# The normalised copy of a core's own tokens, made in fp32 on GpSimd during the attention instead of on VectorE in the last key tiles

### What does this kernel compute?

```python
def rms_norm(x, g):
    xf = x.astype(jnp.float32)
    y = xf * lax.rsqrt(jnp.mean(xf * xf, axis=-1, keepdims=True) + EPS)
    return (y * g.astype(jnp.float32)).astype(x.dtype)

z = rms_norm(x, norm1_g) @ w_in
u, v, c_q, c_kv, k_rope, gate_logits = jnp.split(z, cuts, axis=-1)
y_a = gmlp_branch(u, v, ...)             # own tokens only
y_b = mla_branch(c_q, c_kv, k_rope, ...) # own queries, all 8192 keys of the sequence
gates = jax.nn.sigmoid(gate_logits).reshape(B, S, 2, D)
merged = gates[:, :, 0, :] * y_a + gates[:, :, 1, :] * y_b
x = x + merged @ w_out
x = x + conv_gated_mlp(x, norm2_g, w_up, conv_w, conv_b, w_down)
```

### Which lines change?

The rows of the reciprocal norm of tiles 11 to 15 are stored to memory as one row of 512 each (`xr`), and the VectorE products and their stores are gone from the tiles. From the third head's key generation on, one slice `m` of 40 is handled every second generation, of which there are 16 for each head: the SyncE queue loads the fp32 slice, GpSimd multiplies it by the broadcast row of the norm, in place, and then by the gain to bf16, and the queue stores the product to `xs`. The buffers lie in the query rows of heads 0 and 1, which are no longer read by then.

```diff
+    xf = [a[:, 0:1024].bitcast(F32) for a in (qr_, qx_)]
+    xo = [qr_[:, 1024 + i * 512:1536 + i * 512] for i in range(2)]
+    rxb = qx_[:, 1024:2048].bitcast(F32)
+    XGEN = {24 + 2 * m: m for m in range(40)}
...
 # sp_prog, in the loop of the key tiles
         for t in range(16):
-            if t >= 12:
-                spill(4 * (t - 12))
-                spill(4 * (t - 12) + 1)
             e.wait_ge(a_U, t + 1)
...
-            if t >= 12:
-                spill(4 * (t - 12) + 2)
-                spill(4 * (t - 12) + 3)
+            if t >= 11:
+                if t > 11:
+                    e.wait_ge(d_rx, 16 * (t - 11))
+                e.wait_ge(a_rx, t + 1)
+                e.dma_start(out=xr[t - 11:t - 10, :], in_=rx[t % 2][0:1, :]).then_inc(d_rx, 16)
...
-        for m in range(16, 20):
-            spill(m)
...
 # sp_prog, in the loop of the key generations of heads 1 to 7
             e.wait_ge(d_kx, 128 + 32 * (i + 1))
+            if i == 23:
+                e.wait_ge(p_s, 256)
+                e.wait_ge(d_rx, 16 * 5)
+                load_rxb(0)
+                load_xf(0)
+                load_xf(1)
+            if i - 1 in XGEN:
+                m = XGEN[i - 1]
+                e.wait_ge(a_xn, m + 1)
+                n = XT[m // 8][1]
+                e.dma_start(out=xs[m // 8][:, m % 8 * n:(m % 8 + 1) * n], in_=xo[m % 2][:, 0:n]).then_inc(d_xs[m % 2], 16)
+                if m % 8 == 7 and m < 39:
+                    load_rxb(m // 8 + 1)
+                if m + 2 < 40:
+                    load_xf(m + 2)
...
 # dve_prog
-        def x_norm(m):
...
-                stt(xo[r % 3][:, 0:n], xf[m % 3][:, kk, 0:n], col("n1g", r % 8), rx[(11 + i) % 2][:, 0:n]).then_inc(a_xn, 1)
...
-            if t >= 12:
-                x_norm(4 * (t - 12))
             c_mean(t)
-            if t >= 12:
-                x_norm(4 * (t - 12) + 1)
             kr_scale(t)
             c_norm(t)
-            if t >= 12:
-                x_norm(4 * (t - 12) + 2)
             kr_rope(t)
-            if t >= 12:
-                x_norm(4 * (t - 12) + 3)
         k_norms(14)
-        for m in range(16, 20):
-            x_norm(m)
-        for i, c in enumerate((14, 13, 13)):
-            e.wait_ge(d_xs[i], 16 * c)
+        e.wait_ge(d_rx, 16 * 5)
...
 # pool_prog
         phase_end(e, 1)
+        for m in range(40):
+            n = XT[m // 8][1]
+            e.wait_ge(d_tq, 128 + 16 * (m // 8 + 1))
+            e.wait_ge(d_xf[m % 2], 16 * (m // 2 + 1))
+            if m >= 2:
+                e.wait_ge(d_xs[m % 2], 16 * (m // 2))
+            tt(xf[m % 2][:, 0:n], xf[m % 2][:, 0:n], rxb[:, 0:n], ALU.mult).then_inc(a_xf, 1)
+            e.wait_ge(a_xf, m + 1)
+            tt(xo[m % 2][:, 0:n], xf[m % 2][:, 0:n], col("n1g", m % 8).to_broadcast([128, n]), ALU.mult).then_inc(a_xn, 1)
```

More of the change, by code:

```diff
@@ L113, in build @@
     xs = nc.dram_tensor("xs", [5, 128, 4096], BF16, kind="Internal").ap()
+    xr = nc.dram_tensor("xr", [5, 512], F32, kind="Internal").ap()
     xq3 = xq.rearrange("(k p) t -> p k t", p=128)
@@ L167, in build @@
     wukT = wuq[:, 6144:8192]
-    xo = [wuq[:, 8192 + i * 512:8704 + i * 512] for i in range(2)]
     wuq = k3(wuq[:, 0:6144], 3)
@@ L185, in build @@
     t_ki = cqn[:, 0:4096].bitcast(I32)
-    xf = [k3(cqn[:, i * 2048:(i + 1) * 2048].bitcast(F32), 2) for i in range(3)]
     cqn = k3(cqn, 3)
@@ L194, in build @@
     Tq = cosP
-    xo += [mem.alloc(512, BF16, "slx")]
     mem.free("slx", "wA")
@@ L281, in build @@
     d_tq = sem("d_tq")
-    d_xf = [sem("d_xf%d" % i) for i in range(3)]
-    d_xs = [sem("d_xs%d" % i) for i in range(3)]
+    d_xf = [sem("d_xf%d" % i) for i in range(2)]
+    d_xs = [sem("d_xs%d" % i) for i in range(2)]
+    d_rx = sem("d_rx")
     d_xn = [sem("d_xn%d" % i) for i in range(5)]
+    a_xf = sem("a_xf")
     a_xn = sem("a_xn")
@@ L441, in load_xf, with load_rxb @@
         def load_xf(m):
[L442 to L453, removed]
+            c0, n = XT[m // 8]
+            e.dma_start(out=xf[m % 2][:, 0:n], in_=xq3[:, m % 8, c0:c0 + n]).then_inc(d_xf[m % 2], 16)
+        def load_rxb(i):
+            e.dma_start(out=rxb, in_=xr[i:i + 1, :].partition_broadcast(128)).then_inc(d_tq, 16)
         table(0)
@@ L513, in sp_prog @@
             e.wait_ge(d_kx, 128 + 32 * (i + 1))
+            if i == 23:
[13 more added lines that the diff above has]
+                    load_xf(m + 2)
         e.wait_ge(p_s, 128 * (H - 1))
-        for i, c in enumerate((14, 13, 13)):
-            e.wait_ge(d_xs[i], 16 * c)
+        e.wait_ge(d_xs[0], 16 * 20)
+        e.wait_ge(d_xs[1], 16 * 20)
         e.dma_start(out=xnt[0], in_=xs[1].rearrange("p (k n) -> p k n", k=8)).then_inc(d_xn[0], 16)
@@ L1076, in x_rstd @@
             if t >= 13:
-                e.wait_ge(a_xn, 8 * (t - 12))
+                e.wait_ge(d_rx, 16 * (t - 12))
             act(rx[t % 2], lnx, AF.Exp, scale=-0.5).then_inc(a_rx, 1)
```

### What does the profiler show before the change?

One profiled execution on the slowest core, in us unless ns is written; L12 is line 12 of the kernel. 1 busy time (PEld: TensorE's weight loads), 2 busy tenths in 40 slices (PEclk: granted clock), 3 DMA queues, 4 the chain that ended last, 5 costly groups with the idle time before them and its releaser, 6 DMA issues.

```text
span 2721.6 us, 57330 instructions; the slowest of 8 cores (2711.1 to 2721.6 us)
## 1 busy us (share of the span) xinstructions
PE 2530.5 (93%) x18774; PEld 1198.9 (44%) x18774; DVE 1971.3 (72%) x1773; ACT 1683.4 (62%) x1893; POOL 373.6 (14%) x326
## 2 busy tenths in 40 slices
PE   4887787999999999999999999989899989999999
PEld 1343335444444444444444444434444434444444
DVE  3445596999999999999999998956311257744981
ACT  4554383988999989999998998932211124421440
POOL 1110050000000000000000000013422223431440
PEclk9998898999999999999999999989999999999999
DMA  9766422000000000000000002420443244684655
GB/s 191 133 117 164 108 53 69 2 13 17 12 15 13 16 16 12 17 12 15 17 12 16 12 16 44 99 32 1 82 43 32 43 95 50 73 128 86 78 73 121
DMA packets 143157, 146.20 MB, mean 54 GB/s; under 512 B 43936, under 2 KB 111648, under 8 KB 141984
## 3 DMA queue, kind: packets, MB, share of 16 engines
q0 software_dynamic: 91200, 69.51, 19.0%
q1 hardware_dynamic: 51680, 73.03, 10.1%
HBM read 166.39 MB, written 13.11 MB: 66 GB/s over the span
## 4 chain that ended last, share of the span: by engine, by line
PE 75%; DVE 9%; DMA 5%; issue 5%; ACT 4%; SPq 1%; POOL 0%; DVEq 0%; ACTq 0%; POOLq 0%
PE psum L329 34%; PE psum L785 7%; PE psum L803 6%; PE psum L789 6%; PE psum L787 6%; PE psum L812 6%; DVE big L1295 6%; PE psum L1044 5%; ACT big L1053 4%; DVE big L1286 2%; DMA big<-big 2%; DMA xs<-big 2%; DMA big<-wA 1%; PE psum L831 1%; PE psum L832 1%
## 5 line engine op out<-in xcount | busy, mean ns | idle before, releaser
L1053 ACT ACTIVATE big<-psum,big 128x1024 bf16<-128x1024 f32 (+2 forms) x1133 | 1219.3, 1116 | 374.6 <-PE psum L329 272.6
L1295 DVE TENSOR_TENSOR big<-big 128x2048 f32<-128x2048 bf16 (+5 forms) x589 | 1252.2, 2130 | 73.3 <-ACT big L1053 31.2
L329 PE MATMUL psum<-big 128*128 128x512 bf16 (+4 forms) x6671 | 1160.3, 327 | 121.3 <-ACT big L1053 87.3
L329 PEld LDWEIGHTS psum<-big 128*128 128x128 bf16 x6671 | 529.1, 98 | 716.7 <-issue 224.5
L1053 ACT ACTIVATE big<-psum 128x512 bf16<-128x512 f32 (+5 forms) x539 | 328.2, 639 | 420.3 <-PE psum L329 364.3
L785 PE MATMUL psum<-big 64*128 64x512 bf16 x1024 | 386.7, 378 | 20.6 <-DVE big L1542 9.2
L786 PE MATMUL psum<-big 64*128 64x512 bf16 x1024 | 388.4, 379 | 0.0
L790 PE MATMUL psum<-big 64*128 64x512 bf16 x1024 | 385.7, 377 | 0.0
L788 PE MATMUL psum<-big 64*128 64x512 bf16 x1024 | 385.7, 377 | 0.0
L789 PE MATMUL psum<-big 64*128 64x512 bf16 x1024 | 385.5, 376 | 0.0
L787 PE MATMUL psum<-big 64*128 64x512 bf16 x1024 | 385.3, 376 | 0.0
(11 more groups left out here) (95 smaller groups left out, 1772.9 us busy)
## 6 DMA issues: line engine op xcount, KB each, us to landing
big<-wup POOLq DMA_DIRECT2D x44, 512.0 KB, 7.0
big<-big SPq DMA_DIRECT2D x288, 64.0 KB, 2.0
big<-xkv POOLq DMA_DIRECT2D x16, 1024.0 KB, 10.8
big<-wdn POOLq DMA_DIRECT2D x16, 704.0 KB, 8.5
big<-big SPq DMA_DIRECT2D x80, 128.0 KB, 2.3
big<-xq SPq DMA_DIRECT2D x16, 512.0 KB, 5.6
big<-xq SPq DMA_DIRECT2D x4, 2048.0 KB, 19.3
out<-big SPq DMA_DIRECT2D x32, 256.0 KB, 5.4
```

The source lines that it names most:

```text
L329: inst = e.matmul(out, lhsT=l, rhs=rh, start=(i == 0), stop=(i == len(pairs) - 1))
L1053: return e.activation(out=out, in_=in_, func=func, **kw)
L1295: return e.tensor_tensor(out=out, in0=in0, in1=in1, op=op)
```

### What were the times without the change?

| what | before |
|---|---|
| time, median of 3 runs | 2722.88 us |
| time of the profiled execution | 2723.11 us |
| its span, slowest core | 2721.6 us |
| TensorE (PE) busy | 2530.5 us, 93% |
| VectorE (DVE) busy | 1971.3 us, 72% |
| ScalarE (ACT) busy | 1683.4 us, 62% |
| GpSimd (POOL) busy | 373.6 us, 14% |

### What was predicted before the run?

The prediction took the attention to have nothing idle (in 500 us TensorE busy 486.5, VectorE 476.0). Its terms, 2723 - 35 + 60, gave 2748 us; it forecast 2745 us, between 2700 and 2778.

### What happened to the run time?

Slower: a run takes 0.71% more time than it did.

The changed kernel takes 2751.64 us (median of 7 runs) against 2723.44 us. Leaving out the runs in which a whole die was slowed by a lower clock, it takes 1.0071 times as long, with a 95% interval of 1.0047 to 1.0096, or 13 to 26 us more. In the profiled execution cores 0, 1, 6 and 7 had, for some 160 us each, a granted clock of 0.81.

A forecast was written before the change was run, and what follows sets the result against it.

The forecast's parts named there:

- The tiles give back 35 us: Key tiles 12 to 15: without the products they keep 14.37 us a tile, so the long query projections start at about 276 us.
- VectorE's sums and GpSimd's products hold each other off: Attention: VectorE's running sum and GpSimd's products both take inputs from SBUF, so one engine holds the other off.
- The products block VectorE for 80 of their 94 us: Attention: 64 GpSimd products of 512 columns and 16 of half the width take about 94 us, blocking VectorE for say 80.
- VectorE's idle time absorbs 20 us of it: Attention: over the 830 us in which the slices run, VectorE's idle time absorbs some 20 us, leaving about 60 us cost.
- the prediction's slowest case: Attention: every product blocks VectorE fully, nothing absorbed, 94 us, stalls reach TensorE through eight probability buffers; 2782 us or more.
- The sum: Whole kernel: 2723 us less 35 from the tiles plus 60 in the attention makes 2748 us.

### Why was the prediction right in direction, and which terms were off?

The main cause of the measured outcome: the work that left the key tiles comes back as contention in the attention. GpSimd's 80 products hold VectorE's running sums of the probabilities off for 40 us (2371 in place of 2290 ns, 496 times), and the attention takes 39.6 us longer, which is more than the 33.3 us by which it now starts earlier. With the products cut to one column and every transfer kept, the kernel took 2691.25 us; with the products at full width and no transfers it took 1.0066 times the time before, as the changed kernel does (1.0071).

- *The tiles give back 35 us.* Right. The old pace of 14.37 us a tile holds to tile 15 (262.80 us; 262.6 had been worked out), the long projections start at 274.23 us (276 had been said), and the attention starts 33.3 us earlier. The kernel with this part alone took 30 to 32 us less than before.
- *VectorE's sums and GpSimd's products hold each other off, since both take their inputs from SBUF.* Right. It had been read from a 64x512 product of VectorE that took 1093 ns beside GpSimd's in the queries, where some 570 would do. The trace before bears that out: 29 of these 32 products met one GpSimd product each, and each took 544 to 554 ns plus the time that the two overlapped (902 ns with 356 ns of overlap, 1364 with 818). In the attention a sum that began just behind a product took 3.40 us in place of 2.29. The Trainium skill, on the page "SBUF — State Buffer", section "Who interferes with whom", says that a VectorE instruction with two SBUF inputs contends with a GpSimd instruction that reads SBUF, that this contention is an exclusive lock, and that issue order decides who blocks. The trace agrees on who waits: 60 of the 80 products began while a sum ran, and waited for it. That VectorE then loses less than a product's length is the next point.
- *The products block VectorE for 80 of their 94 us.* This term was twice too large: 40 us, or 0.50 us for a product, where a wide one takes 1.0 to 1.3 us when nothing holds it off. It was sized as if a product held VectorE off for its whole length. But where GpSimd comes second it waits through the rest of VectorE's sum at no cost to the kernel, and only its own rest, 0.65 us in the case shown, falls on the next sum. Where it came first, 0.01 us ahead of a sum, it cost 1.11 us. GpSimd pays the larger part: a first product of 512 columns takes 2256 ns on average. With the products cut to one column, they still waited (1117 and 1699 ns, against 0.19 us where one met nothing) and the sums stayed at 2290 ns.
- *VectorE's idle time absorbs 20 us of it.* Wrong: almost nothing was absorbed. VectorE's sums were late by 40 us and the attention grew by 39.6; with the products and no transfers it was 47 and 42.4, with 160 products 76 and 72.5. The 24 us in 500 that the profile shows VectorE idle were no reserve. By the waits, the reason is that VectorE copies the next head's values out of PSUM in the order of its sums, and TensorE needs the pair of PSUM banks that they sit in: its waits for that copy rose from 5.7 to 39.2 us between 700 and 1650 us. The eight probability buffers, through which the prediction's slowest case passed the stalls on, were not the way: ScalarE waited 0.2 us for VectorE's sums. Whether another order of VectorE's work would have absorbed some of it was not tried.
- *The sum.* The two errors had opposite signs: 60 us of cost were forecast and 40 measured, so on core 3 the change costs 8 us in all (2729.6 against 2721.6), where 25 had been forecast. The ratio of 1.0071, which goes by the slowest core of each run, is worth 19 us: some 11 more, which go with stretches of a lowered clock on pairs of cores, told below. What sets these off stayed open, and the prediction had no such term. That the forecast of 2745 us lies so near the measured 2751.64 is thus in part luck.

### What carries over to other kernels?

Work moved to an idle engine is not free when it shares a path with an engine that is at its limit: count what the idle engine's instructions do to the busy one, here half a microsecond for each product, of 1.0 to 1.3 us for the wide ones. Idle time in a profile need not be a reserve: in this stage, with two engines busy for 95% and 97%, almost none of the delay was hidden. And contention shows in the mean duration of the busy engine's own instructions, so compare those before and after (2290 to 2371 ns) rather than its own idle time, which hardly moved (62.6 us ahead of these sums before, 59.3 after).

### What was not expected of the hardware?

A product of one column waited for VectorE as one of 512 does, and left VectorE's sums untouched: the two engines' cost is not symmetric, and a GpSimd instruction's own length and what it costs VectorE are different numbers.

In four of the eight cores of the changed kernel's profiled run the granted clock went to 0.81 for 160 us, on cores 6 and 7 at 529 us and on cores 0 and 1 at 1404 us (windows of core 7 after; columns as above):

```profile
500.00:529.00 29.00, 25.17 (x216) 11.72 (x212) 27.85 (x14) 25.18 (x25) 0.00 (x0) 1.00 0.03 6
529.00:689.00 160.00, 159.10 (x1204) 67.92 (x1202) 132.76 (x72) 126.37 (x124) 0.00 (x0) 0.81 0.06 14
689.00:1000.00 311.00, 298.75 (x2671) 143.34 (x2666) 296.52 (x156) 278.71 (x278) 50.69 (x24) 1.00 0.10 25
```

TensorE was busy ahead of it and through it, at 7.5 matmuls a microsecond in it (1204 in 160 us) and 8.6 behind it (2671 in 311 us): some 20 us lost, and core 7 ends 20.1 us behind core 3. It came before the first product on core 7, so the products did not set it off there. Whether the change makes such stretches more likely was not settled. Among the runs that the ratios count, 7 of the 14 with full-width products (the change, all products without transfers, and 160 products) had cores with a mean clock about 0.01 below that of the same kernel's other runs, and none of 15 without them had (9 of the kernel before, 3 with products of one column, 3 with none), so a link is not excluded. The value of 0.81 is neither of the clock's two levels (1.2 and 2.4 GHz), and both halves of the stretch show it alike (0.81 from 529 to 609 us and from 609 to 689 us).

In the last key tiles, TensorE of core 3 kept its clock in the changed kernel. Before, the clock fell while TensorE stood still in a tile with stores, for 7.02 us ahead of 227.22 us (windows of core 3 before, then after):

```profile
230.00:270.00 40.00, 29.57 (x174) 13.08 (x173) 22.95 (x37) 17.04 (x30) 2.52 (x2) 0.84 0.69 177
```

```profile
230.00:270.00 40.00, 32.43 (x246) 15.92 (x246) 15.40 (x30) 24.41 (x44) 2.54 (x2) 1.00 0.15 34
```

The granted clock of 0.84 is a mean: it was 0.55 from 227 to 234 us, a stretch mostly at the lower level (1.2 GHz), and 1.00 (2.4 GHz) from 234 to 255 us. After the change the same 40 us are all at full speed, with 246 matmuls in place of 174; the waits for the stores that are gone have their part in that too.
